# A decoder block on eight cores: FFNs over pairs of 512-token tiles with a ring of 6 weight slots, in place of single tiles with 11 slots

## The diff under test

The FFNs work on pairs of tiles (1024 tokens, `NR` = 8 rows of 128), so one block of gate, up or down weights serves both tiles. As the activations of a whole FFN over a pair are twice as large, an FFN is cut into two halves of 12 and 10 slices of 128 hidden columns: the gate products of a half, then its down products for 8 rows and both halves of the output, added to h each time (twice as many additions). `cover` says which half FFN follows the projections of tile i and carries its retention: a half of the first FFN of the next pair, and for the last pair a half of the second FFN of the pair before. The ring has 6 slots in place of 11; the stream has 376 block uses in place of 640. Blocks are cast in their first use or first two uses (two or three for `in`), 130 casts in place of 280, and stored in the last of them. All norms but the first two are transposed by DMA, where 15 of 24 were transposed on TensorE. Scratch tiles share memory (kcos with PT, ksin with btok, junk with sg32, and the early copy of x with qkT, krot and v_tok), and rope has one buffer in place of two. ScalarE's order of the norms and transposes is the last long piece below (only its new lines).

```diff
+NR = 8
 KC = 8
 NF = 22
-NG = 11
+FH = (12, 10)
+F0 = (0, 12)
 H = 4
 C = 128
 EPS = 1e-6
 NSTREAM = 80
-NS = 11
-LAG = 4
+NS = 6
+LAG = 3
+SCRATCH = 4096
...
-        hbuf = [sb(f"h{i}", [128, NTT, D], F32) for i in range(2)]
+        hbuf = [sb(f"h{i}", [128, NR, D], F32) for i in range(2)]
-        xnT = sb("xnT", [128, KC, T], BF)
+        xnT = sb("xnT", [128, KC, 2 * T], BF)
-        actT = sb("actT", [128, NF, T], BF)
+        actT = sb("actT", [128, FH[0], 2 * T], BF)
...
+        def cover(i):
+            p, half = divmod(i, 2)
+            return (p + 1, 0, half) if p < last else (last - 1, 1, half)
+
+        def unit(p, ff, f, sub):
+            return ffn_no(p, ff) * 2 * NF + 4 * (f // 2) + 2 * sub + f % 2
+
+        def units_of(half):
+            return [(f, sub) for j in range(F0[half], F0[half] + FH[half], 2) for sub in range(2) for f in (j, j + 1)]
+
+        def down_no(p, ff, half, dh, row):
+            return ffn_no(p, ff) * 32 + half * 16 + dh * 8 + row + 1
...
+        def enqueue_gates(p, ff, half):
+            enqueue("a2" if ff else "a1", p, F0[half], F0[half] + FH[half])
+
+        def enqueue_down(p, ff, half):
+            enqueue("b2" if ff else "b1", p, 6 * half, 6 + 5 * half)
+
+        for half in range(2):
+            enqueue_gates(0, 0, half)
+            enqueue_down(0, 0, half)
+        for p in range(NP):
+            for half in range(2):
+                enqueue("in", 2 * p + half, 0, 10)
+                enqueue_gates(*cover(2 * p + half))
+                enqueue("wo", 2 * p + half, 0, 4)
+                enqueue_down(*cover(2 * p + half))
+            if p < last - 1 or p == last:
+                for half in range(2):
+                    enqueue_gates(p, 1, half)
+                    enqueue_down(p, 1, half)
...
-        stored_at = {k: min(1 + k % 4, NT - 1) for k in range(NSTREAM)}
+        stored_at = {k: k % 2 + (33 <= k < 43) for k in range(NSTREAM)}
...
+                half, m = (0, 4 * k + 3) if k < 6 else (1, 4 * (k - 6) + 3)
+                return s_pb, down_no(i, st == "b2", half, m // FH[half], NR - 1)
...
-            def down(ti, ff, dh, tt):
-                a = a_idx(ti, ff)
-                for f in range(NF):
-                    m = dh * NF + f
-                    w = need("b2" if ff else "b1", ti, m // 4)[:].rearrange("p (a d) -> p a d", a=4)
-                    if tt == 0 and dh == 0:
-                        e.wait_ge(s_act, a * NF + f + 1)
-                    r = e.matmul(out=psum[4 + tt][:], lhsT=actT[:, f, tt * 128:(tt + 1) * 128],
-                                 rhs=w[:, m % 4, :], start=(f == 0), stop=(f == NF - 1))
-                r.then_inc(s_pb, 1)
+            def down_half(p, ff, half):
+                nf = FH[half]
+                for dh in range(2):
+                    for row in range(NR):
+                        if h_down(p, ff, half, dh, row) > 4:
+                            e.wait_ge(s_h, h_down(p, ff, half, dh, row) - 4)
+                        for f in range(nf):
+                            m = dh * nf + f
+                            w = need("b2" if ff else "b1", p, 6 * half + m // 4)[:].rearrange("p (a d) -> p a d", a=4)
+                            if dh == 0 and row in (0, NTT):
+                                e.wait_ge(s_act, unit(p, ff, F0[half] + f, row // NTT) + 1)
+                            r = e.matmul(out=psum[4 + row % 4][:], lhsT=actT[:, f, row * 128:(row + 1) * 128],
+                                         rhs=w[:, m % 4, :], start=(f == 0), stop=(f == nf - 1))
+                        r.then_inc(s_pb, 1)
...
+            down_half(0, 0, 0)
+            gates(0, 0, 1)
+            down_half(0, 0, 1)
+            for p in range(NP):
+                for half in range(2):
+                    ti = 2 * p + half
+                    projections(ti)
+                    gates_beside(ti)
+                    for dh in range(2):
+                        for tt in range(NTT):
+                            wout(ti, dh, tt)
+                    down_half(*cover(ti))
+                if p < last - 1 or p == last:
+                    for half in range(2):
+                        gates(p, 1, half)
+                        down_half(p, 1, half)
...
+            def transpose_x(kind, ti, tt):
+                n = norm_no[kind, ti]
+                p, sub = divmod(ti, 2)
+                e.wait_ge(s_pa, xnT_free(p, kind == "n2"))
+                e.wait_ge(s_xnb, 4 * n + tt + 1)
+                e.dma_start_transpose(out=xnT[:, :, sub * T + tt * 128:sub * T + (tt + 1) * 128],
+                                      in_=xnb[:, tt, :]).then_inc(xT_sem[tt], 16)
...
+            def transpose_mix(ti, tt):
+                n = norm_no["nm", ti]
                 if ti > 0:
...
+                    e.wait_ge(s_wo, ti * 8)
+                e.wait_ge(s_xnb, 4 * n + tt + 1)
+                e.dma_start_transpose(out=xmT[:, :, tt * 128:(tt + 1) * 128],
+                                      in_=xnb[:, tt, :]).then_inc(xT_sem[tt], 16)
...
+            for p in range(NP):
+                projections(2 * p)
+                for r, (f, sub) in enumerate(units_of(0)):
+                    silu(*cover(2 * p)[:2], f, sub)
+                    retention_piece(2 * p, r)
+                    if 16 <= r < 20:
+                        norm_mix(2 * p + 1, r - 16)
                 for tt in range(NTT):
...
+                    transpose_mix(2 * p + 1, tt)
+                projections(2 * p + 1)
+                for r, (f, sub) in enumerate(units_of(1)):
+                    silu(*cover(2 * p + 1)[:2], f, sub)
+                    retention_piece(2 * p + 1, r)
+                    if 14 <= r < 18:
+                        norm2(2 * p, r - 14)
                 for tt in range(NTT):
...
+                    transpose_x("n2", 2 * p, tt)
                 for tt in range(NTT):
...
+                    norm2(2 * p + 1, tt)
+                    transpose_x("n2", 2 * p + 1, tt)
+                if p < last:
+                    for tt in range(NTT):
+                        norm_mix(2 * p + 2, tt)
+                        transpose_mix(2 * p + 2, tt)
+                else:
+                    for row in range(NR):
+                        final_norm(last - 1, row)
+                if p < last - 1:
+                    silus(p, 1, 0)
+                    for r, (f, sub) in enumerate(units_of(1)):
+                        silu(p, 1, f, sub)
+                        if 8 <= r < 12:
+                            norm1(2 * p + 4, r - 8)
+                    for tt in range(NTT):
+                        transpose_x("n1", 2 * p + 4, tt)
+                    for tt in range(NTT):
+                        norm1(2 * p + 5, tt)
+                        transpose_x("n1", 2 * p + 5, tt)
+                    for row in range(NR):
+                        final_norm(p, row)
+            for half in range(2):
+                silus(last, 1, half)
+            for row in range(NR):
+                final_norm(last, row)
 
...
+            def store_block(m):
+                if is_stored(m):
+                    e.wait_ge(cast_sem[m % NS], 16 * n_cast[m])
+                    e.dma_start(out=scr[blk_no[m]], in_=ring[m % NS][:]).then_inc(wb_sem[m % NS], 16)
+
...
```

More of the change, by code:

```diff
@@ L69, in build_nc @@
         pscale_t = sb("pscale_t", [128, 4], F32)
-        rope_t = [sb(f"rope{i}", [128, NTT, 128], F32) for i in range(2)]
+        rope_t = sb("rope", [128, NTT, 128], F32)
         ident = sb("ident", [128, 128], BF)
@@ L106, in build_nc @@
         wb_sem = [sem(f"wb{i}") for i in range(NS)]
[L107 to L110, removed]
+        x_sem = [[sem(f"x{b}_{t}") for t in range(NR)] for b in range(2)]
+        o_sem = [[sem(f"o{b}_{t}") for t in range(NR)] for b in range(2)]
+        xs_sem = [sem(f"xs{t}") for t in range(NTT)]
+        rope_sem = sem("rope")
         g_sem = [sem(f"g{i}") for i in range(4)]
@@ L184, in build_nc @@
[L184 to L198, removed]
@@ new lines, in down_no @@
+        def down_no(p, ff, half, dh, row):
+            return ffn_no(p, ff) * 32 + half * 16 + dh * 8 + row + 1
+        norm_order = [("n1", 0), ("n1", 1), ("n1", 2), ("n1", 3), ("nm", 0)]
+        h_order = [("b1", 0, 0), ("b1", 0, 1)]
+        for p in range(last):
+            norm_order += [("nm", 2 * p + 1), ("n2", 2 * p), ("n2", 2 * p + 1), ("nm", 2 * p + 2)]
+            h_order += [("wo", 2 * p), ("b1", p + 1, 0), ("wo", 2 * p + 1), ("b1", p + 1, 1)]
+            if p < last - 1:
+                norm_order += [("n1", 2 * p + 4), ("n1", 2 * p + 5)]
+                h_order += [("b2", p, 0), ("b2", p, 1)]
@@ new lines, in build_nc, with h_down @@
+        norm_order += [("nm", NT - 1), ("n2", NT - 2), ("n2", NT - 1)]
+        h_order += [("wo", NT - 2), ("b2", last - 1, 0), ("wo", NT - 1), ("b2", last - 1, 1),
+                    ("b2", last, 0), ("b2", last, 1)]
+        norm_no = {key: n for n, key in enumerate(norm_order)}
+        h_before, count = {}, 0
```

(242 more changed lines are left out.)

717 lines of the change are left out of this document (202 added, 515 removed).

## The computation

```python
def swiglu(x, w1, w3, w2):
    return (jax.nn.silu(x @ w1) * (x @ w3)) @ w2
...
        h = h + 0.5 * swiglu(rmsnorm(h, ffn1_norm[l]), ffn1_w1[l], ffn1_w3[l], ffn1_w2[l])
        u = rmsnorm(h, mix_norm[l])
        proj = u @ w_in[l]                                # 1024 -> 2560
        u_pool, q, k, v, g = jnp.split(proj, ...)
        a = pool_mixer(u_pool, pool_w[l], pool_scale[l])  # trailing means over 2, 4, 8, 16 tokens
        b = retention(q, k, v, g, ret_norm[l])            # 4 heads, chunks of 128 tokens, a state
        h = h + jnp.concatenate([a, b], axis=-1) @ w_out[l]
        h = h + 0.5 * swiglu(rmsnorm(h, ffn2_norm[l]), ffn2_w1[l], ffn2_w3[l], ffn2_w2[l])
    return rmsnorm(h, final_norm)
```

## Where the time went without the edit

| | us |
|---|---|
| median of 3 runs | 2389.26 (2387.78 to 2414.15) |
| profiled execution, span of the slowest core (core 2) | 2389.1 |
| its own time | 2389.1 (slowest of 8 cores, 2374.6 to 2389.1) |
| TensorE busy | 2329.3 (97%), 11900 instructions |
| VectorE, ScalarE, GpSimd busy | 801.0, 778.5, 342.5 |

### Profiler output for the unedited kernel

One profiled execution on the slowest core, in us unless ns is written; L12 is line 12 of the kernel. 1 busy time (PEld: TensorE's weight loads), 2 busy tenths in 40 slices (PEclk: granted clock), 3 DMA queues, 4 the chain that ended last, 5 costly groups with the idle time before them and its releaser, 6 DMA issues.

```text
span 2389.1 us, 35614 instructions; the slowest of 8 cores (2374.6 to 2389.1 us)
## 1 busy us (share of the span) xinstructions
PE 2329.3 (97%) x11900; PEld 1098.8 (46%) x11900; DVE 801.0 (34%) x1283; ACT 778.5 (33%) x1503; POOL 342.5 (14%) x481
## 2 busy tenths in 40 slices
PE   6899999999999999999999999999999999999998
PEld 2344444444444444445444444444444444444443
DVE  2134232533324323244232533225232252342322
ACT  2126222362222533126222352223512244235221
POOL 2133111321112201122000300003000030030000
PEclk9999999999999999999999999999999999999999
DMA  9979999899899986999789755779445484444462
GB/s 184 183 113 181 187 173 172 177 218 200 161 189 197 238 199 141 216 213 286 181 173 242 217 197 163 212 194 256 148 144 196 154 244 146 133 169 141 125 236 80
DMA packets 160878, 440.74 MB, mean 184 GB/s; under 512 B 52160, under 2 KB 56384, under 8 KB 160704
## 3 DMA queue, kind: packets, MB, share of 16 engines
q0 software_dynamic: 41136, 147.38, 37.8%
q1 hardware_dynamic: 80256, 278.96, 35.5%
q10 hardware_dynamic: 39312, 12.14, 3.4%
HBM read 517.61 MB, written 58.72 MB: 241 GB/s over the span
## 4 chain that ended last, share of the span: by engine, by line
PE 87%; DMA 7%; POOL 2%; issue 1%; DVE 1%; ACT 1%; ACTq 0%; SPq 0%; POOLq 0%; DVEq 0%
PE ps L335 49%; PE ps L346 24%; PE ps L358 7%; PE ps L565 4%; DMA ring<-wf 3%; DMA ring<-scr 2%; PE ps L317 1%; DMA y<-h 1%; DMA h<-x 1%; DMA qkT<-x 1%; POOL qs L1282 1%; POOL qsin L1279 0%; POOL qsin L1280 0%; POOL qrot L1285 0%; PE ps L470 0%
## 5 line engine op out<-in xcount | busy, mean ns | idle before, releaser
L335 PE MATMUL ps<-xnT,ring 128*128 128x512 bf16 x5632 | 1243.8, 380 | 6.3 <-DMA ring<-scr 5.3
L335 PEld LDWEIGHTS ps<-xnT,ring 128*128 128x128 bf16 x5632 | 547.9, 98 | 650.5 <-issue 12.6
L346 PE MATMUL ps<-ring,actT 128*128 128x512 bf16 x2816 | 622.9, 382 | 13.6 <-DMA ring<-wf 13.3
L1012 DVE TENSOR_TENSOR actT<-silu,ps 128x512 bf16<-128x512 f32 x352 | 241.9, 687 | 1006.0 <-PE ps L335 887.7
L346 PEld LDWEIGHTS ps<-ring,actT 128*128 128x128 bf16 x2816 | 276.0, 98 | 348.2 <-issue 26.5
L744 ACT ACTIVATE silu<-ps 128x512 f32<-128x512 f32 x352 | 210.5, 598 | 682.3 <-PE ps L335 673.4
L1263 POOL DMA_DIRECT2D ring<-wf x280 | 149.6, 540 | 1288.7 <-PE ps L335 748.9
L358 PE MATMUL ps<-ring,xmT 128*128 128x512 bf16 x1280 | 289.2, 380 | 0.4 <-issue 0.4
L1020 DVE SCALAR_TENSOR_TENSOR h<-ps,h 128x512 f32<-128x512 f32 x128 | 88.3, 691 | 385.9 <-PE ps L346 385.5
L358 PEld LDWEIGHTS ps<-ring,xmT 128*128 128x128 bf16 x1280 | 123.0, 98 | 137.6 <-issue 2.2
L686 ACT ACTIVATE xnb<-h 128x1024 bf16<-128x1024 f32 x72 | 76.1, 1057 | 332.2 <-DVE h L1020 140.0
(11 more groups left out here) (75 smaller groups left out, 1142.0 us busy)
## 6 DMA issues: line engine op xcount, KB each, us to landing
ring<-scr SPq DMA_DIRECT2D x360, 512.0 KB, 4.9
ring<-wf POOLq DMA_DIRECT2D x280, 512.0 KB, 18.2
scr<-ring SPq DMA_DIRECT2D x80, 512.0 KB, 9.6
h<-x SPq DMA_DIRECT2D x32, 512.0 KB, 18.2
y<-h SPq DMA_DIRECT2D x32, 512.0 KB, 12.8
qkT<-x SPq DMA_DIRECT2D x24, 512.0 KB, 11.8
gain<-gains ACTq DMA_DIRECT2D x4, 512.0 KB, 10.5
rope<-c_rope SPq DMA_DIRECT2D x8, 256.0 KB, 5.1
```

The costliest lines, as they stand in the source:

```text
L335: r = e.matmul(out=psum[2 * (f % 2) + half][:], lhsT=w[:, half, kc, :], rhs=xnT[:, kc, :], start=(kc == 0), stop=(kc == KC - 1))
L346: r = e.matmul(out=psum[4 + tt][:], lhsT=actT[:, f, tt * 128:(tt + 1) * 128], rhs=w[:, m % 4, :], start=(f == 0), stop=(f == NF - 1))
L1012: e.tensor_tensor(out=actT[:, f, :], in0=silu_t[f % 2][:], in1=psum[2 * (f % 2) + 1][:], op=ALU.mult).then_inc(s_act, 1)
```

## Timing with the edit

New time over old: 1.030, so slower.

The changed kernel is slower: 1.030 times the kernel before (95% interval 1.023 to 1.038), with single times of 2460.49 and 2471.02 us beside 2387.78 to 2414.15 us. These are the undisturbed runs; in two others the cores of one die ran at a clock of 0.82 to 0.85 and the time was 2760 to 2817 us, and nothing here rests on those. The forecast was 2362 us with a range to 2392.

A forecast was written before the change was run, and what follows sets the result against it. TensorE was taken to bound the kernel, its main products unchanged; 2389 us less about 80 us removed plus about 55 us added gave 2364, put at 2362 us, range 2335 to 2392.

The forecast's parts named there:

- the part of the sum on what is added: Costs: projection blocks 15 us, cast blocks 10 us in each of two projections, other first-pair waits 10, clock 10; about 55 us.
- twice as many additions: On VectorE: additions of 0.69 us each stay under the 2.2 to 2.6 us of a row of products; no cost added.
- 33 us less on TensorE: Norm transposes on TensorE fall from 480 to 64; 480 cost 38.0 us, so 416 fewer give about 33 us.
- a lump of 10 us for the first pair: Other waits of the first pair, including norms transposed by DMA just ahead of projections: 10 us added.
- The slow case that was named: Eight projections each lose 12 us on the fourth block and norms, plus clock: 128 us, about 2437 us; over 2% slower: 0.04.
- The wait for the normalized rows: TensorE's transposes waited 26.0 us in six places for normalized rows; nearly all goes, as most norms run beside gate products.
- Casts: FFN blocks serve 32 products instead of 16, casts fall from 280 to about 130; most of 13.3 and 5.3 us waits go.
- The projections' blocks: Fourth projection block asked for late as three down blocks hold slots: 15 us over six projections, 10 us each in two first.
- 10 us of clock: Time at a lower clock behind the removed gaps, such as 0.91 in one 40 us stretch, comes back: say 10 us.

## Afterwards

### Why the prediction was wrong

**The main cause.** The forecast was 27 us faster and the kernel became 3.0% slower, because ScalarE issues the 88 DMA transposes of the norms in its own in-order stream, half of them right behind their norms. With the very same transposes issued by SyncE the kernel took 2391 us, 0.995 times the kernel before (0.991 to 0.999), against 1.030 for the change as made (1.023 to 1.038). With all norms transposed on TensorE it took 2412 us, ratio 1.005. So neither pairs, nor the ring of 6, nor twice as many additions made it slow on their own. The kernel before issued 36 such transposes from ScalarE too, but those of the second FFN one row later, and TensorE waited for no addition and no Silu.

**How it costs.** Two ways, told apart in part by the run that issued each transpose one row later (2431 us, ratio 1.011). First, ScalarE squared a row, waited for VectorE's normalized row, issued the transpose, and only then began the next row: 4.8 us a row. VectorE's additions stood in order behind those norms, while a row of down products takes 2.2 us, so TensorE ran out of PSUM banks, which the additions free (37.6 us of waits). The later issue took that out of the steady stages: from 1250 to 1300 us TensorE went from 38.53 to 50.00 us busy. All in all it brought back about 46 us (1.030 less 1.011, of 2400). Second, an issue takes 1.25 us at best, but up to 18.6 us in a stretch where blocks are still cast and stored, and the Silus behind it wait (18.3 us of waits on the slowest core). In the run with the later issue four cores had no issue to xnT above 7.4 us and ended at 2362.6 to 2372.9 us; the four with issues to xnT of 11.4 us or more ended at 2406.0 to 2429.4 us, and the slowest one counts. From there to the run with SyncE it is about 38 us more (1.011 less 0.995). That run took the holds off ScalarE, but also the round trips that were left and the waits ahead of an issue for a free buffer, so the 38 us are not the price of the holds alone; and the intervals of the ratios leave some 25 us of doubt on each of the two figures. With SyncE an issue took up to 20 us, too, so the hold did not go away; it moved to an engine with room for it.

**What issuing from another engine saves.** The Trainium skill, "DMA: Bandwidth & Descriptors", section "Issuing engines are not separate DMA queues", states that DMAs started by different engines run on the same 16 DMA engines, and that issuing from several saves only the sequencer's time, "which is usually small relative to the DMA itself". The first half agrees with these traces as far as they go: all queues together kept the 16 engines busy for 50.2% of 2469.5 us with ScalarE issuing and for 52.6% of 2385.0 us with SyncE, 1240 and 1255 us. The second does not hold here: an issue held ScalarE for 1.25 to 18.6 us, against a median of 4.8 us from issue to landing for the transposes to xnT, and the move to SyncE, which took this and the waits ahead of the issues off ScalarE, was worth 3.5% of the kernel.

**The step that failed** was in the part of the sum on what is added. It priced twice as many additions at 0.69 us each on VectorE, found that under the 2.2 to 2.6 us of a row of products, and dismissed them. The duration was right (689 ns). But the additions stand in order among norms that wait for ScalarE, and ScalarE had waits of its own. An engine that is 35% busy was taken for one with room; what counted was what stood ahead of each addition in its stream. The transposes by DMA were priced as 33 us less on TensorE, and on the other side only inside a lump of 10 us for the first pair; that ScalarE would issue them and be held was not in the sum. In place of nothing, the waits on additions and on Silu came to 56 us, and the clock that fell behind the waits is counted apart below. The slow case that was named, 12 us of wait and 4 of clock ahead of each of eight projections, did not happen either: the first projection waited 10.6 us in all, the second 7.7, and none of the other six more than 4.7.

**The other steps.**
- 33 us less on TensorE for the transposes: they fell from 480 to 64, and with this term the waits and the clock add up to the 80 us between the spans. This step held.
- The wait for the normalized rows, 26.0 us, was to go nearly whole, because most norms would stand beside gate products. It fell only to 17.9, all of it in the first 34 us. Of the 26.0 us before, 21.1 lay in the first 25 us as well, ahead of the first gate products, and only two waits of 2.4 us each lay behind:

```profile
145.31 0.61 PE L317 MATMUL ps<-ident,xnb 128*128 128x128 bf16 x8 [2.41 <-DVE xnb L971]
153.08 0.61 PE L317 MATMUL ps<-ident,xnb 128*128 128x128 bf16 x8 [2.42 <-DVE xnb L971]
```

  So the place of these waits was misread, and the term was mis-sized by 18 us.
- Casts: in the FFNs the 13.3 us of waits for cast blocks went, as forecast. But once, at about 615 us, a stored block came 21.9 us late on the slowest core (12.9 us on another, nothing like it on the others), with the transposes' queue taking 79.3% of the 16 engines' time from 600 to 650 us. Such waits came with ScalarE issuing one row later (up to 20.2 us) and with SyncE issuing (up to 13.5 us), though not on every core; with the norms transposed on TensorE no down product waited for a block on any core. So this part goes with the transposes in the DMA engines, whoever issues them. Why three transposes in a row took 30 us there is open.
- The projections' blocks, because the ring of 6 still holds three blocks of the down product: 35 us were forecast, 27 measured (17.4 for cast blocks and 9.5 for stored ones). The size held; how much of it comes from the ring of 6 was not tried alone.
- 10 us of clock were to come back. Instead the mean clock of the slowest core fell from 0.992 to 0.978, which is 35 us more. In each 50 us stretch behind the start with 11 to 22 us of idle time the granted clock was 0.90 to 0.76, a share of it at the lower level of 1.2 GHz, and in the next full stretch it was 1.00 again. (The first 50 us, with 20 us idle, had 0.97.) The low clock follows the waits: with most of them gone it was back at 0.992 to 0.995.

Even freed of ScalarE's part, the change brought 0.5%, not the 1.1% forecast. The start (18 us) and the projections' blocks (26 us) are still there, down products wait 9.5 us for additions and 6.7 for stored blocks, and the clock is no better than before. What one of these is worth alone was not tried.

### What to carry to other kernels

When a DMA goes from one queue to another or grows in number, price the issue on the engine that issues it, in that engine's order, with what stands right behind it: a transpose's issue took 1.25 us at best and up to fifteen times that while blocks were cast and stored. Put such issues where nobody waits behind them, and not between two steps of a loop that another engine follows: moving each issue behind the next row's square alone took the ratio from 1.030 to 1.011. For each in-order engine ask which instruction stands ahead of the one the bottleneck waits for; its busy share, 35% for VectorE here, does not say.

### What the runs showed of the hardware

The transposes used the DMA engines badly. In the changed kernel the queue that carries them moved 25.51 MB (2.43 MB of it are not transposes: with all norms transposed on TensorE it moved that much) in 7.7% of the 16 engines' span, 190 us or 7.5 us per MB; the queue of plain loads and stores moved 214.98 MB in 25.4%, 627 us or 2.9 us per MB. The first moved 271 bytes in a packet, the second 3429.

```profile
q1 hardware_dynamic: 62688, 214.98, 25.4%
...
q10 hardware_dynamic: 94224, 25.51, 7.7%
```

Part of that is the crowd: from 1500 to 2400 us, with no casts about, it was 5.6 against 3.0 us per MB, 1.9 times (8.13 MB in 5.1% and 92.62 MB in 30.6% of that stretch).

The Trainium skill, "Advanced Engine Details and Errata", section "X-Bar Transpose (TRN2)", has transposing DMAs as fast as regular ones; in this trace, with rows of 1024 values from on-chip memory, they took 2.6 times as long per byte over the span and 1.9 times from 1500 to 2400 us.
